# Weight order for the first expert item, constant products on TensorE around the routing, router products ahead of the turned rows

### What does this kernel compute?

```python
def moe_swiglu(xn, w_router, we1, we3, we2):
    logits = jnp.einsum('btd,de->bte', xn, w_router).astype(jnp.float32)
    top_val, top_idx = lax.top_k(logits, TOP_K)
    top_w = jax.nn.softmax(top_val, axis=-1)
    gate = jnp.sum(jax.nn.one_hot(top_idx, N_EXPERTS, dtype=jnp.float32) * top_w[..., None], axis=-2)
    out = jnp.zeros_like(xn)
    for e in range(N_EXPERTS):
        out = out + gate[..., e:e + 1].astype(xn.dtype) * swiglu(xn, we1[e], we3[e], we2[e])
    return out
...
            y, s1, s2, cb = odd_mixer(rms_norm(hp, norm_mix_odd[o]), w_in_odd[o], w_out_odd[o], ...)
            hp = hp + y
...
            hp = hp + moe_swiglu(rms_norm(hp, norm_ffn_odd[o]), w_router[o], we1[o], we3[o], we2[o])
```

### Which lines change?

In the last projection the router products of chunks 5, 6 and 7 come before the transposes of chunks 4 to 7, and four products of constant tiles follow (into bank 7, whose result nobody reads). In the expert stage three such products (into bank 2) stand between the ranks and the gather. And the queue asks for the remaining 24 up blocks of the first item before its first seven down blocks, not after them.

```diff
@@ RouterHead.follow
         elif m == 6:
             self.score(pe, 4)
             self.turn(pe, 2)
+            self.score(pe, 5)
+        elif m == 7:
             self.turn(pe, 3)
-        elif m == 7:
-            self.score(pe, 5)
-            self.turn(pe, 4)
             self.score(pe, 6)
-            self.turn(pe, 5)
             self.score(pe, 7)
-            self.turn(pe, 6)
-            self.turn(pe, 7)
+            for c in range(4, DC):
+                self.turn(pe, c)
+            self.warm(pe, 7, 4)
+
+    def warm(self, pe, bank, times):
+        for _ in range(times):
+            pe.matmul(self.k.ps[:, bank, 0:T], self.k.const("ident"), self.k.ones_wide[:, :], start=True, stop=True)
@@ stage_experts, SyncE
                 for b in range(UP_SLOTS):
                     load_up(k, sp, moe, e, b)
+                ups(0, e, range(UP_SLOTS, UP))
                 for r in range(DOWN_SLOTS):
                     load_down(k, sp, moe, e, r)
-                ups(0, e, range(UP_SLOTS, UP))
                 sp.wait_ge(*tabled.at(1))
@@ stage_experts, TensorE
                 mm.then_inc(*ranked.up())
+                head.warm(pe, 2, 3)
                 pe.wait_ge(*slotted.at(3))
```

### What did one profiled run look like?

How to read it: one execution, slowest core, us unless ns; L and a number is a source line. 1 busy time by engine, 2 the same in 40 slices (tenths; PEclk the granted TensorE clock), 3 DMA queues, 4 the chain that set the end, 5 groups by cost and what they waited for, 6 DMA issues and landing times.

```text
span 1688.9 us, 37061 instructions
## 1 busy us (share of the span) xinstructions
PE 1575.4 (93%) x16637; PEld 1078.4 (64%) x16637; DVE 500.2 (30%) x721; ACT 399.9 (24%) x684; POOL 50.0 (3%) x56
## 2 busy tenths in 40 slices
PE   8988699998989978799999999999999999999993
PEld 6985489998989966595354464554645546445342
DVE  4456545443357765743010000100100001010012
ACT  4345434433246666531000000000000000000001
POOL 0000000000000000000000000000000000000000
PEclk8998899999999998797999999999999999999997
DMA  8466336443515445309979999999999999999994
GB/s 315 162 229 207 102 105 194 156 153 147 175 57 199 150 136 129 83 1 382 417 315 396 411 410 416 408 415 413 409 414 409 411 412 408 407 412 402 414 406 155
DMA packets 155287, 478.91 MB, mean 284 GB/s; under 512 B 30120, under 2 KB 57520, under 8 KB 154883
## 3 DMA queue, kind: packets, MB, share of 16 engines
q1 hardware_dynamic: 152316, 468.95, 72.6%
q0 software_dynamic: 2352, 6.44, 1.0%
q10 hardware_dynamic: 471, 1.24, 0.2%
HBM read 463.83 MB, written 12.77 MB: 282 GB/s over the span
## 4 chain that ended last, share of the span: by engine, by line
PE 49%; DMA 5%; DVE 0%; issue 0%; ACT 0%; DVEq 0%; SPq 0%; POOLq 0%
PE ps L2683 34%; PE ps L2697 14%; DMA down_ring<-in_we_dram 3%; DMA up_ring<-in_we_dram 1%; PE ps L2720 1%; DMA y_rows<-item_y,item_home_now 0%; DMA down_ring<-y_rows 0%; DVE act L2846 0%; PE ps L2712 0%; ACT xn_tokens L2900 0%; PE ps L2725 0%; DVE act L2857 0%; DVEq L2576 0%; DVE at_first L2759 0%; SPq L2628 0%
## 5 line engine op out<-in xcount | busy, mean ns | idle before, releaser
L2683 PE MATMUL ps<-up_ring,item_x 128*32 128x448 f32 x6144 | 583.4, 542 | 3.0 <-DMA up_ring<-in_we_dram 3.0
L2683 PEld LDWEIGHTS ps<-up_ring,item_x 128*32 128x32 f32 x6144 | 233.6, 111 | 347.6 <-issue 346.9
L2697 PE MATMUL ps<-down_ring,hid_t 128*32 128x256 f32 x5376 | 292.6, 379 | 3.6 <-DMA down_ring<-in_we_dram 3.6
L2697 PEld LDWEIGHTS ps<-down_ring,hid_t 128*32 128x32 f32 x5376 | 203.6, 110 | 93.5 <-issue 8.0
L2829 DVE TENSOR_TENSOR hid<-hid,ps 128x1344 f32<-128x1344 f32 x16 | 24.9, 1554 | 698.8 <-PE ps L2683 698.8
L2893 ACT COPY item_y<-ps 128x512 f32<-128x512 f32 x8 | 4.7, 586 | 427.9 <-PE ps L2697 427.9
L1420 PE MATMUL ps<-x_hi_up,w_hi_up 128*128 128x288 f32 x320 | 86.0, 299 | 0.2 <-ACT w_hi_up L525 0.2
L1421 PE MATMUL ps<-x_lo_up,w_hi_up 128*128 128x288 f32 x320 | 86.0, 295 | 0.0
L2891 ACT ACTIVATE hid<-ps 128x1344 f32<-128x1344 f32 x16 | 20.7, 1291 | 247.5 <-PE ps L2683 247.4
L541 PE MATMUL ps<-x_hi_in_odd,w_hi_in_odd 128*128 128x288 f32 x256 | 70.1, 299 | 0.0
L542 PE MATMUL ps<-x_lo_in_odd,w_hi_in_odd 128*128 128x288 f32 x256 | 69.9, 299 | 0.0
(11 more groups left out here) (510 smaller groups left out, 2014.8 us busy)
## 6 DMA issues: line engine op xcount, KB each, us to landing
up_ring<-in_we_dram SPq DMA_DIRECT2D x256, 896.0 KB, 12.7
down_ring<-in_we_dram SPq DMA_DIRECT2D x112, 1024.0 KB, 15.9
ring<-in_w_ffn_dram SPq DMA_DIRECT2D x23, 1024.0 KB, 6.0
ring<-in_w_in_odd_dram SPq DMA_DIRECT2D x9, 2048.0 KB, 7.8
ring<-in_w_in_even_dram SPq DMA_DIRECT2D x6, 2048.0 KB, 8.7
ring<-in_w_ffn_dram SPq DMA_DIRECT2D x5, 2048.0 KB, 7.6
ring<-in_w_out_odd_dram SPq DMA_DIRECT2D x3, 2048.0 KB, 7.8
ring<-in_w_out_even_dram SPq DMA_DIRECT2D x2, 2048.0 KB, 7.8
```

Of the source, the lines that this page charges most:

```text
L2683: mm = pe.matmul(k.ps[32 * q:32 * q + 32, 3 * w + g, 0:FW].rearrange("p (j r) -> p j r", r=GROUP), xg[:, c, g, :], block_of[:, q, :, :], s ...
L2697: mm = pe.matmul(k.ps[32 * q:32 * q + 32, 6 + g // 2, 256 * (g % 2):256 * (g % 2) + 256], hidT[:, 2 * r + j, g, :], block_of[:, j, 256 * q ...
```

### How long did it take before?

| what | before |
|---|---|
| time, median of 3 runs (lowest to highest) | 1694.02 us (1688.14 to 1694.25) |
| profiled execution: its own time / its span | 1691.22 us / 1688.9 us |
| TensorE busy, share of the span | 93% |
| mean granted TensorE clock | 0.957 |
| up products L2683 x6144, busy | 583.4 us |
| down products L2697 x5376, busy | 292.6 us |
| the eight blocks first asked for in the expert stage (SyncE) | issued from 761.69 us on |
| last choosing step on VectorE ends / last transpose on TensorE ends | 761.20 us / 759.62 us |
| transposes L674 near the end of the projection (clock 1.00) | 6 in 0.87 us |
| DMA traffic, 1000 to 1200 us | 412 GB/s, share 1.02 |
| DMA traffic, 1650 to 1660 us | 240 GB/s, share 0.61 |
| last down products L2697 end | 1661.75 us |

### What was expected?

Weight stream (about 109 us per item) and TensorE (108.4 us) were taken as nearly even, so the smaller gain in item 0 counts: the stream's 9.2 - 0.4 us plus 1 to 3 us, about 10.5 us, giving 1683.5 us (8 in 10: 1677 to 1689).

### Faster or slower?

New time over old: 0.9956, so close to no change.

| what | before | after |
|---|---|---|
| time, median of 10 executions each (lowest to highest) | 1694.13 us (1688.14 to 1697.81) | 1686.06 us (1677.68 to 1689.69) |
| ratio after to before, 95% interval | | 0.9956 (0.9937 to 0.9976) |
| span of the profiled execution | 1688.9 us | 1682.5 us |
| first load of the expert stage issued | 761.69 us | 764.80 us |
| gather L2720 (before), L2724 (after) | 14.20 us | 8.58 us |

The kernel is faster by 8.1 us by the medians, 0.44% by the ratio (interval 0.24 to 0.63%).

What follows compares the result with a forecast made beforehand.

Steps and rivals of the forecast that it cites:

- the stream sets the end: Whole expert stage: stream and TensorE nearly even per item, so the end moves only by what both gain in item 0.
- what TensorE gains in item 0 (15 us): First item: TensorE would end it near 883 us instead of 898 us, some 15 us earlier.
- the standstill, its length and why the new order closes it: Item 0: stream stands still 9.2 us, ups in and no down slot free; downs queued behind ups close it.
- a clock that is not held: Gather, strongest counter-case: it ends near 780 us, stream pauses about 5 us, only about 4 us won, 1690 us; no separate chance.
- a further 1 to 3 us because TensorE would end closer behind the last block: End of the kernel: TensorE finishing closer behind the last block adds 1 to 3 us to the stream's gain.
- a clock of 1.00 through the whole gather: Gather in item 0: constant products fill TensorE's pause, clock 1.00 not 0.50, gather about 7 us instead of 14.20 us.
- 15 us won in item 0: First item: faster gather, ranks, counts and first up block, and block 8 there when wanted; end some 15 us earlier.
- a stage start 0.4 us later: End of the projection: four constant products (about 2 us) now end last, so the expert stage may start 0.4 us later.
- faster by over 0.5%: Outcome class for the whole kernel's time, chance 0.70; within 0.5% had 0.26, slower by over 0.5% 0.04.

### Why the forecast of 1683.5 us held in its range, and what it mis-sized

**The main cause: the stream of expert weights stood still for 9.2 us in item 0, the first of the eight experts, and nearly all of that standstill is gone.** The time fell from 1694.13 to 1686.06 us (ratio 0.9956, 0.9937 to 0.9976); the forecast had 1683.5 us, with a range of 1677 to 1689 us. From the first load of the expert stage to the last down product it took 9.3 us less (900.1 to 890.8 us) in the profiled executions, and the standstill (the sum of what is missing from a full DMA share in item 0) fell from 9.2 to 0.2 us. A second profiled execution of the kernel after still had 2.1 us of standstill and took 893.7 us. In seven executions of five kernels, these two and variants of them, this stretch, less the standstill, was 890.7 to 892.1 us each time.

**Right: the stream sets the end.** The forecast set what TensorE gains in item 0 (15 us) against what the stream of weights gains, and took the smaller, that of the stream. With a third of the up products of seven items left out, 168 us of TensorE's work, the stretch shortened by only 3.0 us.

**Right: the standstill, its length and why the new order closes it.** It was read off the DMA share (0.38, 0.02 and 0.76 in three stretches of 5 us) as 9.2 us. In the old order the up blocks ran out while all seven down slots were full and unused; in the new one the down blocks queue behind the ups. The Trainium skill, page "DMA: Bandwidth & Descriptors", section "Queues, rings and completion order", says that each DMA engine takes the descriptors of a ring in their order. The trace agrees: up block 8, asked for at 785.58 us behind seven down blocks, landed 20.34 us later.

**Right in kind, by the traces: the two parts need each other.** The forecast priced a clock that is not held at only 4 us of gain, since the stream would catch up with the eight up slots. With the new order of loads alone, TensorE gathered at half clock and gave back the first slot only 23.8 and 24.1 us after the stage start; the eight slots were full by then, the stream stood still for 5.5 and 6.0 us, and the stretch gained 3.7 and 2.0 us (timed: 0.9961 and 0.9970 of before). With the constant products and the router order alone it gained nothing (900.9 us; timed 0.9993, 0.9974 to 1.0012): TensorE came 5.4 us earlier and then waited 8.2 us for block 8, not 3.0 us. With both it gained 9.3 and 6.4 us in two executions. The times alone do not separate the whole change (0.9956 twice) from the order alone.

**Wrong: a further 1 to 3 us because TensorE would end closer behind the last block.** This is the term that made 10.5 us out of about 9; the forecast gave no row for it. The page before has a DMA share of 0.61 between 1650 and 1660 us, which can be read as a stream that ended at about 1656 us, well ahead of TensorE's end at 1661.75 us. In finer stretches of the kernel before the last blocks trickle in until 1660 us:

```profile
1650.00:1652.00 2.00, 2.00 (x44) 1.19 (x37) 0.00 (x0) 0.00 (x0) 0.00 (x0) 1.00 1.03 408
1652.00:1654.00 2.00, 2.00 (x44) 1.21 (x40) 0.00 (x0) 0.00 (x0) 0.00 (x0) 1.00 0.62 238
...
1658.00:1660.00 2.00, 2.00 (x44) 1.18 (x36) 0.00 (x0) 0.00 (x0) 0.00 (x0) 1.00 0.40 160
```

The kernel after ends in the same way, about 6 us earlier:

```profile
1644.00:1646.00 2.00, 2.00 (x44) 1.26 (x40) 0.00 (x0) 0.00 (x0) 0.00 (x0) 1.00 1.04 416
1646.00:1648.00 2.00, 2.00 (x44) 1.21 (x38) 0.00 (x0) 0.00 (x0) 0.00 (x0) 1.00 0.56 203
...
1652.00:1654.00 2.00, 2.00 (x44) 1.25 (x40) 0.00 (x0) 0.00 (x0) 0.00 (x0) 1.00 0.32 115
```

TensorE ends about 2 us after the last block in both. The change won nothing there: the term was about 0, not 1 to 3 us.

**Wrong: a clock of 1.00 through the whole gather, and 15 us won in item 0.** The constant products filled TensorE's pause, and the gather began at a clock of 1.00; but it took 8.58 us in one execution and 10.88 us in another, not 7 us, because the clock fell to 0.50 before its end; the count stayed at 1.38 us. Counted from the stage start, item 0 gained 11.6 us (136.7 to 125.0 us), not 15 us. The forecast's own terms gave only some 12 us: 7 us saved on the gather, 2 us on ranks, count and first up block, 3 us on the wait for block 8. They measured 5.6, 0.9 and 3.0 us. Most of the rest, 1.8 us, came from the up products behind that wait, which the forecast did not count: they took 56.02 us, starting at a clock of 0.66 (805 to 810 us), and now take 54.26 us. As the stream sets the end, the loss at the gather cost nothing in the first execution, but with no room to spare: the first slot came back 17.3 us after the stage start there and 20.0 us in the second, which cost 2.1 us of standstill. That the forecast came so near rests in part on this luck.

**Not separable: a stage start 0.4 us later.** The forecast took this off its gain, as four constant products now come last ahead of the stage. From the first product of the projection with the late weights to the first load of the expert stage it took 35.2 us before and 35.8 us after, but 36.0 and 35.5 us in two executions with the new order of loads alone, which has the old code there.

The class named likeliest, faster by over 0.5% (chance 0.70), missed narrowly: the ratio stands for 0.44%, and its interval reaches to either side of 0.5%.

### What carries over to other kernels?

When TensorE and the weight stream need nearly the same time for an item (here 108.4 us and, by an estimate from the bytes at 412 GB/s, about 109 us), look for the stretches in which the DMA share falls: their length is what a change could win here, whatever TensorE gained beside it (11.6 us in item 0, 9.3 us at the end). In a queue served in order, ask for blocks in the order of their use, and then see when the first slot is given back; if that is later than the landing of the first ring, the hole only moves. Two parts that win little or nothing alone (here 2 to 4 us and none in the stretch) can win 6 to 9 us together, because each leaves the limit that the other one takes away. These are stretches of one or two profiled executions each; the times do not separate the larger part from the whole.

### What was not expected of the hardware?

The granted clock fell from 1.00 (2.4 GHz) to 0.50 (1.2 GHz) while TensorE showed no pause: in the change it was busy for 5.00 of 5.00 us in each stretch from 765 us on, and the clock fell at about 775 us in one execution and at about 770 us in the other, in the middle of the gather's products of 96 columns. With 15 constant products ahead of it, not 3, the gather began at 778.26 us and the clock fell at about 785 us, again before the gather ended at 786.84 us. With neither, the clock was at 0.50 from the start of the gather: TensorE had paused for 2.1 us (759.62 to 761.75 us) ahead of the ranks, and the clock fell to 0.55 from 762 to 763 us. The Trainium skill, page "TensorE: Matmul & The Clock Gate", section "What's actually happening", says that activity is what releases the throttle. The stretches agree: after the fall the clock came back to 1.00 during the up products. They also show that a busy TensorE in the profile's sense is not enough to hold it.

The last blocks of the stream came at about half the share of DMA (0.62 to 0.32) for some 8 us in both kernels; why is left open.
